# A hybrid decoder step: keys turned by VectorE in 32x32 blocks in place of TensorE, projected keys stored in 128 B pieces, and even tiles of the output product in banks of their own

## The diff under test

Projected keys: keys(i) on VectorE transposes kT in 32x32 blocks into k_by (two instructions for each pair of heads, after the blocks of tile 3), and SyncE stores that in pieces of 32 channels (128 B), 20 stores for each pair of heads instead of 3. TensorE's turn_k, and the copies of ScalarE and VectorE behind it, are gone. The filling of unused rows (fill_rows) is issued before the first key store instead of after it.

Cached keys: a page is loaded by four transfers, each of which places a group of 128 channels on 32 partitions in 512 B pieces; VectorE turns them in 32x32 blocks straight into kT, one instruction for each sample. The channels in kT then lie in another order, so ks_T and qs_T are filled by four copies of 32 partitions, and the block form of the queries (qheads) follows. TensorE's turn_keys and ScalarE's copies are gone, and its order of work in the stage is changed.

Output product: even tiles go to banks 6 and 7, odd ones to 0 and 1. In the routing, choose(1) moves into maxima of the last pair, and weights runs once for all tiles in the expert stage.

```diff
--- before.py
+++ after.py
@@ -1208,6 +1208,13 @@
         def page(sp, b, j):
             return sp.value_load(ptab[0:1, b * NPAGE + j:b * NPAGE + j + 1], min_val=0, max_val=NPOOL - 1)
 
+        def load_key_page(sp, d, i, j, signal):
+
+            keys = ck[bass.ds(page(sp, 2 * d + i, j), 1), :, :].rearrange("a (g r) n -> r (a g) n", r=32)
+            for c in range(4):
+                sp.dma_start(kc[32 * c:32 * c + 32, i, j, :].rearrange("p (g n) -> p g n", g=4),
+                             keys[:, :, P * c:P * (c + 1)]).then_inc(signal, 16)
+
         with phase() as (mem, block):
             def tmp(name, shape):
                 return mem.enter_context(nc.sbuf_tensor(name, shape, F32))
@@ -1242,7 +1249,8 @@
                 pt.append(rows)
             assert o <= W_O_AT + KD * 512
             gflat = gb[:, :, :].rearrange("p a d -> p (a d)")
-            k_tok = gflat[:, 0:NT * P].rearrange("p (t n) -> p t n", t=NT)
+            NKB = TOK // 32 + 1
+            k_by = gflat[:, 0:NKB * 32]
             inv = gflat[:, NT * P:NT * P + 512]
             diag = tmp("diag", [P, 4, P])
             mx = tmp("mx", [P, 2 * NT, 3])
...
@@ -1424,20 +1431,21 @@
                         sp.dma_start(lc[:, b * NPAGE + j, :], cl[bass.ds(page(sp, b, j), 1), :, :]
                                      .rearrange("a p n -> p (a n)")).then_inc(s_lg, 16)
                 for i in range(4):
-                    cols = slice(i * P, i * P + P)
-                    k0 = turned[i - 1, NT - 1, 0] + 3 if i else 2
-                    k1 = turned[i - 1, NT - 1, 1] + 1 if i else 1
-                    sp.wait_ge(s_cp[0], k0)
-                    sp.wait_ge(s_cp[1], k1)
-                    sp.dma_start(kp[0:8 * P, cols].rearrange("(t p) n -> p t n", p=P), k_tok[:, 0:8, :]).then_inc(s_ko[0], 16)
-                    sp.dma_start(kp[8 * P:NPR, cols], k_tok[0:META, 8, :]).then_inc(s_ko[1], 16)
-                    sp.dma_start(ks[:, cols], k_tok[META:META + NSA, 8, :]).then_inc(s_ko[2], 16)
-                    if i >= 1 and i < 3:
-                        rows(i + 1)
                     if i == 0:
                         for k in "kq":
                             sp.wait_ge(s_w[k], 16)
                         fill_rows()
+                    sp.wait_ge(s_kd, i + 1)
+                    for c in range(4):
+                        r, cols = 32 * c, slice(i * P + 32 * c, i * P + 32 * c + 32)
+                        kb = k_by[r:r + 32, :].rearrange("p (b n) -> p b n", b=NKB)
+                        sp.dma_start(kp[0:8 * P, cols].rearrange("(b j) n -> j b n", j=32), kb[:, 0:32, :]).then_inc(s_ko[0], 16)
+                        sp.dma_start(kp[8 * P:NPR, cols], kb[0:META, 32, :]).then_inc(s_ko[1], 16)
+                        sp.dma_start(ks[0:16, cols], kb[META:32, 32, :]).then_inc(s_ko[2], 16)
+                        sp.dma_start(ks[16:48, cols], kb[:, 33, :]).then_inc(s_ko[2], 16)
+                        sp.dma_start(ks[48:64, cols], kb[16:32, 34, :]).then_inc(s_ko[2], 16)
+                    if i >= 1 and i < 3:
+                        rows(i + 1)
                     if i == 3:
                         for n in range(2):
                             sp.wait_ge(s_po[n], 16 * len(range(n, NT, 2)))
@@ -1448,8 +1456,7 @@
                 sp.wait_ge(s_free, bank_of[2, NT - 1, 1] + 1)
                 for i in range(2):
                     for j in range(NPAGE):
-                        sp.dma_start(kc[:, i, j, :], ck[bass.ds(page(sp, i, j), 1), :, :]
-                                     .rearrange("a p n -> p (a n)")).then_inc(s_kv, 16)
+                        load_key_page(sp, 0, i, j, s_kv)
                         sp.dma_start(vc[:, i, j, :], cv[bass.ds(page(sp, i, j), 1), :, :]
                                      .rearrange("a p n -> p (a n)")).then_inc(s_kv, 16)
                 xrow = x_park.rearrange("t p d -> (t p) d")
...
@@ -1495,16 +1503,6 @@
                     for k in range(KD):
                         last = T.matmul(b[:, 0:cn], w[:, k, :], xT[:, k, c0:c0 + cn], start=(k == 0), stop=(k == KD - 1))
                     last.then_inc(s_ring, 1)
-
-                def turn_k(i):
-                    pe.wait_ge(s_free, of_rows[i, 2] + 1)
-                    for g in range(3):
-                        b = turn_bank(g % 2)
-                        for t in range(4 * g, min(4 * g + 4, NT)):
-                            w = min(P, TOK - t * P)
-                            last = T.transpose(b[0:w, (t % 4) * P:(t % 4 + 1) * P], kT[i % 2][:, t * P:t * P + w],
-                                               ident[:, :])
-                        last.then_inc(s_T[g % 2], 1)
 
                 def scores(i, t):
                     if t == 0:
...
@@ -1582,8 +1579,6 @@
                             if t == 4 and bl[0] == 0:
                                 inverses(i, 0)
                     inverses(i, 1)
-                    if i < 3:
-                        turn_k(i + 1)
                     weigh(*waiting)
                     waiting = None
                     inverses(i, 2)
...
@@ -1719,21 +1698,25 @@
                     pn = min(cn, NPR - c0)
                     if u < 3:
                         if pn < cn:
-                            V.tensor_copy(ks_T[:, i, :], b[:, pn:cn])
+                            for a in range(4):
+                                V.tensor_copy(ks_T[32 * i:32 * i + 32, a, :], b[32 * a:32 * a + 32, pn:cn])
                         ins = V.tensor_copy(kT[i % 2][:, c0:c0 + cn], b[:, 0:cn])
                     else:
                         if pn < cn:
-                            V.tensor_scalar(qs_T[:, i, :], b[:, pn:cn], SCALE, None, ALU.mult)
+                            for a in range(4):
+                                V.tensor_scalar(qs_T[32 * i:32 * i + 32, a, :], b[32 * a:32 * a + 32, pn:cn], SCALE, None,
+                                                ALU.mult)
                         ins = V.tensor_scalar(qT[i % 2][:, c0:c0 + cn], b[:, 0:cn], SCALE, None, ALU.mult)
                     ins.then_inc(s_free, 1)
 
                 def keys(i):
-                    taken[0] += 1
-                    dve.wait_ge(s_T[1], taken[0])
+                    dve.wait_ge(s_free, of_rows[i, 2] + 1)
                     if i:
-                        for s in s_ko:
-                            dve.wait_ge(s, 16 * i)
-                    V.tensor_copy(k_tok[:, 4:8, :], bank[5][:, :].rearrange("p (t n) -> p t n", t=4)).then_inc(s_cp[1], 1)
+                        dve.wait_ge(s_ko[0], 64 * i)
+                        dve.wait_ge(s_ko[1], 64 * i)
+                        dve.wait_ge(s_ko[2], 192 * i)
+                    V.transpose(k_by[:, 0:(NKB - 1) * 32], kT[i % 2][:, 0:(NKB - 1) * 32])
+                    V.transpose(k_by[:, (NKB - 1) * 32:NKB * 32], kT[i % 2][:, TOK - 32:TOK]).then_inc(s_kd, 1)
 
                 def turned_block(i, t, bl, u):
                     taken[0] += 1
...
@@ -1775,11 +1757,11 @@
                         for bl in blocks(t):
                             turned_block(i, t, bl, u)
                             u += 1
+                        if t == 3:
+                            keys(i)
                         if t == 5:
                             outputs(i, 0)
                     outputs(i, 1)
-                    if i < 3:
-                        keys(i + 1)
                     outputs(i, 2)
 
 
@@ -1833,7 +1815,7 @@
                 a_, o = carve(o, P)
                 part.append(a_)
             qbd = vflat[:, 0:BS * 320]
-            qdiag = qbd.rearrange("p (b a n) -> p a b n", b=BS, n=80)
+            qheads = qbd[:, 0:BS * 4 * 64].rearrange("p (b h a n) -> p h b a n", b=BS, h=2, a=2)
             at = BS * 320
             lf_q = vflat[:, at:at + BS * NPAGE * 64].rearrange("p (s n) -> p s n", n=64)
             at += BS * NPAGE * 64
...
@@ -2073,11 +2054,10 @@
                 sp.dma_start(w_oh[1], A["w_out"][0].rearrange("(k p) n -> p k n", p=P)[:, :, 512:D]).then_inc(s_wob, 16)
 
                 def load_keys(d):
-                    sp.wait_ge(s_kt, 4 * d)
                     for i in range(2):
+                        sp.wait_ge(s_kc, 2 * d - 1 + i)
                         for j in range(NPAGE):
-                            sp.dma_start(kc[:, i, j, :], ck[bass.ds(page(sp, 2 * d + i, j), 1), :, :]
-                                         .rearrange("a p n -> p (a n)")).then_inc(s_k[i], 16)
+                            load_key_page(sp, d, i, j, s_k[i])
 
                 def load_values(d):
                     if d >= 1:
@@ -2245,11 +2225,8 @@
 
                 def project(t, quarter, part_=slice(0, 4)):
 
-                    if quarter == 0:
-                        if t == NT - 1:
-                            pe.wait_ge(s_uc, 4)
-                        elif t >= 1:
-                            pe.wait_ge(s_res, t)
+                    if quarter == 0 and part_.start == 0 and t >= 2 and t % 2 == 0:
```

(136 more changed lines are left out.)

## The computation

```python
def project(x, w_in, b_f):
    z = x @ w_in
    ...
    return q, k, v, logf, u, p

def fox_sample(q, k, v, logf, k_past, v_past, lf_past):
    P, T = k_past.shape[1], q.shape[1]
    K = jnp.concatenate([k_past.astype(k.dtype), k], axis=1)
    ...
    s = jnp.einsum('bqhd,bkhd->bhqk', q, K, preferred_element_type=jnp.float32) * SCALE
    s = s + cum[:, P:].transpose(0, 2, 1)[..., None] - cum.transpose(0, 2, 1)[:, :, None, :]
    ...
    pr = jax.nn.softmax(jnp.where(mask, s, NEG_INF), axis=-1)
    return jnp.einsum('bhqk,bkhd->bqhd', pr.astype(V.dtype), V)
...
        k_past = cache_k[page_table, l].reshape(bs, past_len, N_HEADS, HEAD_DIM)
        ...
        att = fox_sample(q, k, v, lf, k_past, v_past, lf_past).reshape(bs, n_new, D_ATT)
        ...
        xs = post_norm_block(xs, jnp.concatenate([att, ys, yq], axis=-1), *blk_w)
```

## Where the time went without the edit

| | |
|---|---|
| time, median of 3 runs | 949.27 us (942.24 to 953.62) |
| the profiled execution | 948.53 us, span 946.7 us |
| mean granted TensorE clock | 0.985 |
| TensorE busy | 880.4 us, 93% of the span, 4991 matmuls |
| VectorE busy | 473.6 us, 50% |
| ScalarE busy | 295.3 us, 31% |
| DMA | 71261 packets, 18088 of them under 512 B, 173.23 MB, mean 183 GB/s |

### Its profile

How to read it: one execution, slowest core, us unless ns; L and a number is a source line. 1 busy time by engine, 2 the same in 40 slices (tenths; PEclk the granted TensorE clock), 3 DMA queues, 4 the chain that set the end, 5 groups by cost and what they waited for, 6 DMA issues and landing times. The chain is left out here.

```text
span 946.7 us, 13674 instructions
## 1 busy us (share of the span) xinstructions
PE 880.4 (93%) x4991; PEld 554.0 (59%) x4991; DVE 473.6 (50%) x1324; ACT 295.3 (31%) x589; POOL 213.1 (23%) x297
## 2 busy tenths in 40 slices
PE   5899999989999999999879999999889999999965
PEld 5655555546566556556555444454659787887521
DVE  5589969921443443444652432576663232322157
ACT  6761423630323323323541424232400001000312
POOL 3068200000201126673102011034110000000065
PEclk9999999999999999999998999999989999999998
DMA  9560000253995203531835112136989999998295
GB/s 239 122 236 1 1 1 1 81 178 92 383 424 193 70 24 112 181 111 45 287 117 180 46 45 87 28 123 230 361 281 316 326 376 317 373 371 304 91 335 232
DMA packets 71261, 173.23 MB, mean 183 GB/s; under 512 B 18088, under 2 KB 36575, under 8 KB 65687
## 3 DMA queue, kind: packets, MB, share of 16 engines
q1 hardware_dynamic: 62727, 141.64, 44.2%
q0 software_dynamic: 8368, 30.41, 8.9%
q10 hardware_dynamic: 96, 0.26, 0.1%
HBM read 113.24 MB, written 59.11 MB: 182 GB/s over the span
## 5 line engine op out<-in xcount | busy, mean ns | idle before, releaser
L1496 PE MATMUL banks<-xT,arena 128*128 128x384 f32 (+1 forms) x384 | 123.8, 478 | 6.0 <-DVE mx L1707 4.1
L2264 PE MATMUL banks<-arena,mixT 128*128 128x512 f32 x256 | 117.8, 606 | 0.0
L1496 PEld LDWEIGHTS banks<-xT,arena 128*128 128x128 f32 x384 | 71.4, 190 | 56.3 <-DVE mx L1707 10.8
L2438 PEld LDWEIGHTS banks<-mixT,arena 128*128 128x128 f32 x576 | 79.2, 194 | 5.9 <-issue 5.8
L1615 ACT ACTIVATE arena<-arena,mx 128x128 f32<-128x128 f32 (+8 forms) x72 | 58.5, 813 | 77.0 <-DVE mx L1707 76.5
L2438 PE MATMUL banks<-mixT,arena 128*128 128x160 f32 (+1 forms) x576 | 80.9, 301 | 0.0
L2264 PEld LDWEIGHTS banks<-arena,mixT 128*128 128x128 f32 x256 | 47.2, 194 | 50.0 <-issue 50.0
L2873 POOL DMA_INDIRECT arena<-y_park,slot_s x17 | 16.2, 951 | 212.1 <-DMA y_park<-arena 207.2
L535 PE MATMUL banks<-mixT,xT 128*128 128x512 f32 x144 | 62.7, 594 | 0.0
L2438 PEld LDWEIGHTS banks<-mixT,v_tok 128*128 128x128 f32 x448 | 60.3, 190 | 3.1 <-issue 3.1
L2438 PE MATMUL banks<-mixT,v_tok 128*128 128x160 f32 (+1 forms) x448 | 61.1, 296 | 0.0
(11 more groups left out here) (432 smaller groups left out, 1315.2 us busy)
## 6 DMA issues: line engine op xcount, KB each, us to landing
arena<-in_w_down SPq DMA_DIRECT2D x16, 1024.0 KB, 13.8
arena<-in_w_gate SPq DMA_DIRECT2D x9, 1024.0 KB, 14.3
arena<-in_w_up SPq DMA_DIRECT2D x9, 1024.0 KB, 14.7
x_slots<-xT SPq DMA_DIRECT2D x4, 2048.0 KB, 13.9
y_park<-xT SPq DMA_DIRECT2D x4, 2048.0 KB, 30.4
arena<-x_slots SPq DMA_DIRECT2D x64, 128.0 KB, 9.2
y_park<-arena SPq DMA_DIRECT2D x16, 512.0 KB
v_tok<-in_w_gate SPq DMA_DIRECT2D x7, 1024.0 KB, 11.8
```

What stands on the lines that cost most here:

```text
L1496: last = T.matmul(b[:, 0:cn], w[:, k, :], xT[:, k, c0:c0 + cn], start=(k == 0), stop=(k == KD - 1))
L2264: last = T.matmul(bank[half], mixT[:, k, META + t * P:META + (t + 1) * P], w_oh[half][:, k, :], start=(k == 0), stop=(k == KD - 1))
L2438: last = T.matmul(bank[gu_bank(e) + which][:, CAP * j:CAP * j + n], w[:, k * DE + j * P:k * DE + (j + 1) * P], xall[:, e % 5, k, 0:n], sta ...
```

## A guess before measuring

The prediction took TensorE to bound the kernel before and after: 949.3 - 2 (attention) - 17.7 (cached turns) - 1 (output-product waits) + 1 (new waits) + 2 (lower clock) = about 932 us, range 921 to 946.

## Timing with the edit

Run time went up by 1.4%.

The changed kernel takes 965.11 us (955.87 to 967.89, 4 runs), the one before 950.3 us (942.24 to 953.62, 4 runs): a ratio of 1.0144, 95% interval 1.0099 to 1.0189. It is slower by 1.4%, where 932 us was forecast. All ratios here compare fast runs of both kernels taken side by side, so they need not be the quotients of the medians beside them.

What follows compares the result with a forecast made beforehand.

Steps and rivals of the forecast that it cites:

- new waits: Start of the sampled-token stage: TensorE waits for VectorE's first turns of cached keys, 1 us added.
- What bounds the kernel: TensorE, on both sides: Whole kernel: TensorE bounds before and after, busy 19.56 to 20.00 of every 20 us in the sampled-token stage.
- The gain from 64 turns, 17.7 us: Sampled-token stage: 64 turns of cached keys leave TensorE at 0.276 us each, 17.7 us saved.
- The gain from 36 turns of projected keys, about 10 us of work in all: Attention: 36 turns (4.2 + 1.2 us) and 3.3 us of waits leave TensorE; 2 of about 10 us kept.
- The waits for the output product, 1 us: Sampled-token stage: even tiles get own banks, so 1.5 us of waits for VectorE nearly go; 1 us counted.
- VectorE's turns, hidden: Twelve VectorE turns at 2.044 us, about 25 us added; those of cached keys should stay hidden.
- The end of the attention: TensorE done near 486 us, next stage's loads landing at 490 to 496 us, so 2 of 10 us kept.
- A lower clock after the hole, 2 us: After the longer gap at the attention's end: a little more time at the lower clock, 2 us added.
- The small pieces as the danger: Attention's end: slow 128 B pieces, loads 15 to 20 us after 496, maxima delayed: near 956 us; slower had 0.07.

## Review

### Why the prediction was wrong

The prediction was 932 us, from 949.3: 17.7 us for the turns of cached keys, 1 for waits of the output product, 2 kept of 10 for the turns of projected keys, less 3 for new waits and a lower clock. The changed kernel takes 965.11 us, 1.4% more than before. The main cause is the hole that it opens at the end of the attention: TensorE stands idle there for 16.9 us, where it waited 2.5 us before, because the loads that the next stage needs are issued behind the last key store and now start 22.5 us later. With only that store put behind the loads, the same kernel takes 942.4 us, 1.1% less than before. Besides, its expert stage, whose instructions on TensorE are the same, is 12 us longer; some of that goes with the hole, and the cause of the rest stays open. Between the two profiled executions the gains are 6.6 us in the attention and 4.9 in the stage of the sampled tokens; the losses are 14.3 us at the hole, 12.1 in the expert stage and 3.5 elsewhere.

**What bounds the kernel: TensorE, on both sides.** Right for the stage of the sampled tokens. TensorE is busy for 164.92 of the 168.0 us of the sampled-token stage after the change, too, and the work taken from it shortens that stage. At the end of the attention it is not so any more: there the loads end last.

**The gain from 64 turns, 17.7 us: mis-sized by more than half.** I took the mean length of a turn, 0.276 us, times 64. But matmuls overlap in the pipeline: a turn lasts 273 ns, and the next starts 109 ns after it. The busy time of the group, in the same row of the trace, had the price: 56 turns, 7.4 us busy. All 64, in the stage before the change:

```profile
L2334 PE MATMUL banks<-ident,arena 128*128 128x128 f32 x64 | 9.4, 294 | 2.5 <-PEq L117 2.5
```

64 turns are 9.4 us, 0.15 us each. Of these the stage gave 4.9 us (4.5 in a second pair of traces): TensorE's busy time fell by 6.6 us (171.47 to 164.92) and its idle time rose by 1.7. In the changed kernel TensorE waits 1.3 us and 1.8 us for the router, first for a copy by ScalarE, then for the choice of experts on VectorE; its own order of work and VectorE's routing were both moved by the change:

```profile
L2279 PE MATMUL banks<-pick,arena 128*128 128x16 f32 x14 | 2.8, 273 | 1.3 <-ACT arena L2626 1.3
...
L2289 PE MATMUL banks<-arena,v_tok 128*128 128x64 f32 (+2 forms) x6 | 1.1, 260 | 1.8 <-DVE arena L2973 1.8
```

The Trainium skill, page "TensorE: Matmul & The Clock Gate", section "Back-to-back issue gap", gives the spacing in a stream of weight loads and matmuls, which both set together, as about 81 ns for 128 columns. The trace agrees in kind and not in size: at 2.4 GHz, eight of these f32 turns in a row took 1.04 us in all and started 109 ns apart, with a weight load of 141 ns for each and 273 ns for each matmul by itself.

**The gain from 36 turns of projected keys, about 10 us of work in all: too large by a third.** Here the busy time was taken, 4.2 + 1.2 us, with 3.3 us of waits before these turns, and the turns of the first pair of heads. From the first score to the last weighted value, TensorE's busy time fell by 5.2 us, as those 5.4 say, but its idle time by 1.4 only (18.4 to 17.0): part of the waits moved to other instructions. The attention became 6.6 us shorter; with the projected part alone, 5.3 us.

**The waits for the output product, 1 us.** They went, as forecast: before, 1.3 us stood ahead of TensorE's turns of the stream behind VectorE's residual; after, no wait stands ahead of that group in this stage. But 3.1 us of waits for the router are new, where I had allowed 1 us for new waits, and looked for them at the stage's start; the loss is larger than the gain.

**VectorE's turns, hidden.** Right: no wait of TensorE is put down to them. They are cheaper, too, than the 2.044 us that I took from the expert stage: 1.214 us for 128x1024 cached keys, 1.300 us for 128x1088 projected ones. The turn in the expert stage has the same size but other access patterns and other neighbours, so the row of another place was an upper bound only.

```profile
L2889 DVE STREAM_TRANSPOSE arena<-arena x8: 1192/1214/1239, 514.6 to 633.6; 128x1024 f32<-128x1024 f32 x8
...
L1718 DVE STREAM_TRANSPOSE gb<-arena x4: 1300/1300/1301, 258.9 to 458.8; 128x1088 f32<-128x1088 f32 x4
```

**The end of the attention: the mechanism named, its size missed. This is the step that turned the sign.** I said that TensorE would be done near 486 us and the loads land at 490 to 496 us, which eats up the gain of the attention. TensorE was done at 489 us, the loads landed at 504 us, and the hole ate the gains of both stages. I counted the 20 issues (7.5 us more). I gave no time to two other things: that each page of keys is now four issues (7.5 us more), and that the last store, which I named as coming after tile 3, waits 7.4 us longer for its keys. Together the stream's loads start 22.5 us later. The stream's loads stood last in that row: before, they landed at 483 us against TensorE's end at 494, a slack of 11 us; after, 21 us later. With three stores in place of twenty for each pair of heads (the stored rows are then in the wrong order), the hole is 8.6 us. With the projected part alone, and so without the additional issues for pages, it is 10.7 us.

**A lower clock after the hole, 2 us.** Not so at that place: the granted clock is at 1.2 GHz, the lower level, at the start of that stage with and without a long hole, for its first 5.8 us before and 5.3 after (mean 0.71 of 2.4 GHz in the first 10 us before, 0.73 after), and the 256 output products take 118.7 us in place of 117.8.

**The small pieces as the danger.** The way to the other side that I named, 956 us, had the 128 B pieces slow to land and VectorE's turns in the way of the attention. The loads did land late, 8 us after 496, but not by these causes: the attention became 6.6 us shorter, and with TensorE's turns kept and only the stores cut to 128 B, in 20 transfers for each pair of heads, the kernel takes 951.76 us, a ratio of 1.001 (0.9966 to 1.0054). While the changed kernel issued its last key store, the 16 DMA engines were busy for 0.38 of the time:

```profile
460.00:470.00 10.00, 7.99 (x80) 5.43 (x79) 6.24 (x28) 4.54 (x9) 1.13 (x3) 1.00 0.38 57
```

That is 16 x 0.38 x 10 us = 61 us for some 4,500 packets, 13 to 14 ns each. The packet records of the traces have 13 ns for one of 128 B and 28 to 30 ns for one of 512 B. So the pieces move at about half the rate, but a whole store of 512 KB is only 4 us of 16 engines. The Trainium skill, page "DMA: Bandwidth & Descriptors", section "Specifications", asks for at least 512 B for line rate; the half rate agrees, and at this size it costs nothing. What cost time in the store were the issues on SyncE, 0.42 to 0.56 us each for most of them.

**The expert stage, 12 us longer, not in the sum at all.** I let it stand as before, since TensorE does the same work there. But before the change it stands at two limits at once: for 140 us of it TensorE is busy without a gap, and the DMA engines that bring the experts' weights are full (share 1.04). The loads just keep ahead of TensorE. In the same part of the changed kernel they don't:

```profile
710.00:850.00 140.00, 140.00 (x868) 115.02 (x867) 44.01 (x43) 11.84 (x23) 0.00 (x0) 1.00 1.04 346
```

```profile
715.00:855.00 140.00, 131.76 (x796) 106.11 (x795) 38.94 (x40) 10.82 (x21) 0.00 (x0) 0.98 1.05 330
```

The 12.1 us are 8.3 of additional idle time of TensorE and 3.9 of additional busy time (208.8 to 212.6). In the traces' clock records the granted clock is at 1.2 GHz for 13.7 us of the stage in place of 6.8, and one such stretch begins in a wait of TensorE of 4.6 us; at half the speed, I estimate the 6.9 us more at up to 3.4 us of the busy time:

```profile
832.60:839.40 6.80, 5.72 (x7) 2.52 (x8) 0.00 (x0) 0.00 (x0) 0.00 (x0) 0.50 1.02 319
```

Of the additional idle time the profile puts 2.2 us down to a load of weights and 1.5 to rows that VectorE turns, and names nothing for 4.6; in the second trace it puts 4.5 down to loads of weights. These come more slowly: from issue to landing a load of 1 MB takes 17.9 us (median) in place of 14.3 to 14.7. By the packet records of the stage, in two traces of each kernel, a packet of 1 KB takes 75 and 77 ns in the changed kernel and 69 before, one of 4 KB 178 and 171, one of 8 KB 380 and 377 against 366 and 358. In the attention stage the 8 KB packets take 316 to 318 ns and the 16 KB ones 626 to 630 in both kernels.

- It belongs to the kernel and is not luck: 226.7 and 226.5 us, against 214.6 and 213.2. TensorE's idle time in the stage is 14.1 and 14.3 us, against 5.8 in both traces before.
- It is not the cached part (214.6 us with that alone), and not the small pieces or their number (214.7 us with those alone).
- A late start of the loads brings some of it: with only the loads held back in the kernel before, 219.0 us; with the hole closed in the changed kernel, 220.7 and 218.8.
- The other 5 to 6 us go with the rest of the projected part: VectorE's turns in place of TensorE's, the later store of the last pair, the filling of rows that is issued ahead of the first store, or something else in which the programs differ. These were not tried apart, and why work from before 490 us should slow loads after 700 us stays open.

### What to carry to other kernels

Price work that is taken from TensorE by the busy time of its group, not by the mean of an instruction times the count: here 0.15 us against 0.276 us for each turn. When a change adds transfers to a queue that also issues the next stage's loads, list all issues from the first moved one to the last needed one, with when each can start, and compare with the slack at the stage's end: 11 us of slack against 22 us of delay turned a gain into a loss, and moving one store behind the loads gave it back. Where TensorE is busy without a gap and the DMA engines are full as well, don't take the stage as fixed: a few per cent less from the loads shows there as waits.

### What the runs showed of the hardware that I had not expected

- 128 B pieces from SBUF to HBM cost 13 ns of a DMA engine each, 512 B pieces 28 to 30 ns; this kernel, which stores 2 MB of keys while the DMA engines have room (share 0.38), runs as fast with 128 B pieces as with 512 B pieces (ratio 1.001, 0.9966 to 1.0054).
- VectorE turns 128x1024 f32 in 32x32 blocks in 1.21 us at one place of this kernel and in 2.04 us at another, with other access patterns.
- The expert stage, with the same work on TensorE and the same bytes to move, took 213.2 to 214.7 us in the four traces without the turns of projected keys on VectorE and with loads in time, and 218.8 to 226.7 us in the other seven, though the kernels differ only in what comes ahead of it (and, for some, in the routing, which alone changed nothing: 214.6 us).
